# The key blocks' sums on VectorE, the convolution's taps one unit later, and the first MLP products ahead of the last output projection

### Which function is being tuned?

```python
def rmsnorm(x, g):
    xf = x.astype(jnp.float32)
    y = xf * lax.rsqrt(jnp.mean(xf * xf, axis=-1, keepdims=True) + EPS)
    return (y * g.astype(jnp.float32)).astype(x.dtype)
...
# dilated_window_attention(q, k, v, window, dilation, slopes), per block of 128 queries
    scores = jnp.einsum('brnqhe,brnkhe->brnhqk', qb, kw,
                        preferred_element_type=jnp.float32) * (E ** -0.5)
...
    scores = jnp.where(mask[:, None], scores + bias, NEG_INF)
    m = jnp.max(scores, axis=-1, keepdims=True)
    p = jnp.exp(scores - m)
    denom = jnp.sum(p, axis=-1, keepdims=True)      # (B,d,nb,H,q,1)
    o = jnp.einsum('brnhqk,brnkhe->brnqhe', p, vw.astype(jnp.float32))
    o = o / jnp.swapaxes(denom, 3, 4)
...
        shift1, scale1, gate1, shift2, scale2, gate2 = jnp.split(mod, N_MOD, axis=-1)
        h = rmsnorm(x, g_norm_mix[l]) * (1.0 + scale1) + shift1
        proj = h @ w_in[l]
        q, k, v, cb, cc, cx, g_a, g_b = jnp.split(proj, split_pts, axis=-1)
...
        y_attn = o_attn.reshape(B, S, ATTN_OUT_WIDTH).astype(x.dtype) @ w_branch_attn[l]
        u = causal_short_conv(cc * cx, conv_w[l])
        y_conv = (cb * u) @ w_branch_conv[l]
        ba, bb = jnp.split(b_gate[l], 2)
        merged = jax.nn.sigmoid(g_a + ba) * y_attn + jax.nn.sigmoid(g_b + bb) * y_conv
        x = x + gate1 * (merged @ w_out[l])
        h2 = rmsnorm(x, g_norm_mlp[l]) * (1.0 + scale2) + shift2
        x = x + gate2 * (jnp.square(jax.nn.relu(h2 @ w_mlp_in[l])) @ w_mlp_out[l])
    return rmsnorm(x, g_norm_final)
```

### What does the change do?

The addition of the two key blocks' probabilities goes from GpSimd to VectorE, where it is issued for the next pair, between the accumulation of this pair's result and the bias of the scores two pairs on. In the convolution, the second and third tap are issued with unit m = 2 (ahead of its product with cb) in place of m = 1. The two P1 products of the MLP's first step are issued ahead of tile 7's output projection, and their evictions wait for its end; two banks of the turn are skipped for it. The last gate sum of tile 7 and tile 7's flips of kp 0 and 2 go to VectorE. The first load of v's weights waits for the last load of the modulation's weights (wst7) in place of an early one (wst1). In the last group of the MLP's second half, the residual is added in two parts, the first ahead of P3.

```diff
@@ -265,8 +265,10 @@
                     self.pe_flip(E, t - 1)
 
 
+        self.pe_p1(E, 0, 0)
         for i in range(4):
             self.pe_out(E, 7, i)
+        self.turn += 2
         for G in range(4):
             for i in range(8):
                 self.pe_mlp_in(E, G, i)
@@ -454,7 +456,10 @@
             if t == 0:
                 E.wait_ge(self.sem('wo'), 16)
         for half in range(2):
-            b = self.take(E, ('o', t, i, half))
+            if t == 7 and i == 3:
+                b = self.take(E, ('o', t, i, half), self.slot['o', 7, 0, half][0])
+            else:
+                b = self.take(E, ('o', t, i, half))
             for f in range(8):
                 mm = E.matmul(self.psf(b), lhsT=self.mrg[:, f, i * 128:(i + 1) * 128],
                               rhs=self.wo[:, f, half * 512:(half + 1) * 512], start=f == 0, stop=f == 7)
@@ -472,18 +477,30 @@
                                      identity=self.idb)
             mm.then_inc(self.full[b], 1)
 
-    def pe_mlp_in(self, E, G, i):
-
-
-        h = self.hs[G % 2]
+    def pe_p1(self, E, G, i):
+
         if i == 0:
             E.wait_ge(self.sem('hs%d' % (G % 2)), (32, 64, 96, 128)[G])
-        banks = {}
-        for name, wi, hi, bank in (('P1', 0, 0, 'a'), ('P6', 4, 4, 'x'), ('P2', 1, 1, 'a'), ('P7', 5, 5, 'x'),
+        for p in (2 * i, 2 * i + 1):
+            q, c = self.place[p]
+            if G == 0:
+                E.wait_ge(self.sem('w1s'), 4 * q + 4)
+            b = self.take(E, ('P1', G, p))
+            for k in range(4):
+                mm = E.matmul(self.psf(b), lhsT=self.w1t[q][:, 0, k, c * 128:(c + 1) * 128], rhs=self.hs[G % 2][0][:, k, :],
+                              start=k == 0, stop=k == 3, skip_group_check=True)
+            mm.then_inc(self.full[b], 1)
+
+    def pe_mlp_in(self, E, G, i):
+
+
+        h = self.hs[G % 2]
+        if G or i:
+            self.pe_p1(E, G, i)
+        banks = {('a', p): self.slot['P1', G, p][0] for p in (2 * i, 2 * i + 1)}
+        for name, wi, hi, bank in (('P6', 4, 4, 'x'), ('P2', 1, 1, 'a'), ('P7', 5, 5, 'x'),
                                    ('P5', 3, 3, 'y'), ('P4', 2, 6, 'x'), ('P3', 6, 2, 'y')):
             for p in (2 * i, 2 * i + 1):
-                if G == 0 and name == 'P1':
-                    E.wait_ge(self.sem('w1s'), 4 * self.place[p][0] + 4)
                 if i == 0 and hi >= 3 and p == 0:
                     E.wait_ge(self.sem('hT'), 4 * G + (2, 3, 1, 4)[hi - 3])
                 b = self.take(E, (name, G, p), banks.get((bank, p)))
@@ -595,8 +612,6 @@
         for G in range(4):
             for i in range(8):
                 self.act_mlp_in(E, G, i)
-                if G == 0 and 1 <= i <= 2:
-                    self.act_flip(E, 7, (2 * i - 2,))
         for g in range(16):
             b = self.wait_full(E, ('P1', 'o', g))
             if g:
@@ -615,7 +630,7 @@
                 E.wait_ge(self.sem('xo_add'), 4 * g + 4 - r)
             else:
                 E.wait_ge(self.sem('xo_add'), 63)
-                E.wait_ge(self.sem('last'), 2)
+                E.wait_ge(self.sem('last'), 3)
             if g or not r:
                 E.wait_ge(self.sem('sq3'), 2 * g + 1 - r)
             E.activation(out=self.junk2, in_=self.xo[q % 4], func=AF.Square,
@@ -745,13 +760,10 @@
         E.wait_ge(self.sem('var2'), t + 1)
         E.activation(out=sums[:, 4:8], in_=sums[:, 0:4], func=AF.Sqrt).then_inc(self.sem('sd2'), 1)
 
-    def act_flip(self, E, t, kps=range(4)):
-        if t < 7:
-            self.wait_free(E, ('cb', t + 1, 7))
-            E.wait_ge(self.sem('carry'), 8 * t + 16)
-        else:
-            E.wait_ge(self.sem('h2d'), 16 * t)
-        for kp in kps:
+    def act_flip(self, E, t):
+        self.wait_free(E, ('cb', t + 1, 7))
+        E.wait_ge(self.sem('carry'), 8 * t + 16)
+        for kp in range(4):
             b = self.wait_full(E, ('h2', t, kp))
             for kk in range(2):
                 k = kp * 2 + kk
@@ -765,6 +777,8 @@
             b = self.wait_full(E, ('P1', G, 2 * i + s))
             if n:
                 E.wait_ge(self.sem('relu'), 8 * n - 2)
+            else:
+                self.wait_full(E, ('o', 7, 3, 1))
             E.activation(out=self.pv1[s][0], in_=self.psf(b), func=AF.Copy).then_inc(self.free[b], 1)
 
     def act_mlp_in(self, E, G, i):
@@ -849,6 +863,7 @@
             if gp == 0:
                 self.dve_scores(E, 0)
                 self.dve_scores(E, 1)
+                self.dve_sum(E, 0)
             if pm == 0 and 3 <= hi <= 4:
                 self.dve_ada(E, 2 * hi - 2)
                 self.dve_ada(E, 2 * hi - 1)
@@ -866,6 +881,7 @@
                 E.wait_ge(sem('oT'), 8 * (j - 1) + pm // 2 + 1)
                 E.tensor_copy(out=self.acc[:, :, pm * 256:(pm + 1) * 256],
                               in_=self.psf(b).rearrange('p (c t) -> p c t', c=2)).then_inc(free[b], 1)
+            self.dve_sum(E, gp + 1)
             if gp + 2 < 192:
                 self.dve_scores(E, gp + 2)
         for s in range(8):
@@ -888,9 +904,10 @@
         for G in range(4):
             for i in range(8):
                 self.dve_mlp_in(E, G, i)
-                if G == 0 and i in (1, 3, 5):
+                if G == 0 and i in (0, 3, 5):
                     self.dve_w1(E, 6 + i // 2)
                 if G == 0 and 1 <= i <= 2:
+                    self.dve_flip(E, 7, 2 * i - 2)
                     self.dve_flip(E, 7, 2 * i - 1)
                 first = 3 if G else 4
                 if first <= i <= first + 3 and G < 3:
@@ -1003,6 +1020,16 @@
         E.tensor_tensor(out=self.sbt[gp % 3][:, v], in0=self.psf(b)[:, v], in1=self.bias4[hi % 2][:, v],
                         op=ALU.add).then_inc(self.free[b], 1)
 
+    def dve_sum(self, E, gp):
+
+        if gp == 192 or self.pair(gp)[2]:
+            return
+        pt4 = self.PT[gp % 3].rearrange('p (b t q) -> p b t q', b=2, t=2)
+        E.wait_ge(self.sem('pt'), gp + 1)
+        if gp >= 3:
+            self.wait_full(E, ('pv', gp - 3))
+        E.tensor_tensor(out=self.PS[gp % 3], in0=pt4[:, :, 0, :], in1=pt4[:, :, 1, :], op=ALU.add).then_inc(self.sem('ps'), 1)
+
     def dve_pv(self, E, gp):
         hi, qb, s0 = self.pair(gp)
         d = DIL[HEADS[hi][1]]
@@ -1041,13 +1068,13 @@
                 E.wait_ge(sem('carry'), v)
                 E.wait_ge(sem('tap2'), v)
             E.tensor_tensor(out=z[:, 2:514], in0=self.psf(b), in1=self.ccs, op=ALU.mult).then_inc(self.free[b], 1)
+        elif m == 2:
             E.wait_ge(sem('tap0'), v + 1)
             E.scalar_tensor_tensor(out=u, in0=z[:, 1:513], scalar=self.convw[:, c * 3 + 1:c * 3 + 2], in1=u,
                                    op0=ALU.mult, op1=ALU.add).then_inc(sem('tap1'), 1)
             E.wait_ge(sem('tap1'), v + 1)
             E.scalar_tensor_tensor(out=u, in0=z[:, 2:514], scalar=self.convw[:, c * 3 + 2:c * 3 + 3], in1=u,
                                    op0=ALU.mult, op1=ALU.add).then_inc(sem('tap2'), 1)
-        elif m == 2:
             b = self.wait_full(E, ('cb', t, c))
             E.wait_ge(sem('tap2'), v + 1)
             E.tensor_tensor(out=self.yT[:, c, :], in0=self.psf(b), in1=u, op=ALU.mult).then_inc(self.free[b], 1)
@@ -1059,6 +1086,10 @@
         E.tensor_tensor(out=self.sb[s], in0=self.psf(b), in1=self.sb[s], op=ALU.mult).then_inc(self.free[b], 1)
         b = self.wait_full(E, ('ya', t, f))
         E.tensor_tensor(out=self.sa[s], in0=self.psf(b), in1=self.sa[s], op=ALU.mult).then_inc(self.free[b], 1)
+        if t == 7 and f == 7:
+            E.wait_ge(self.sem('mrg'), 63)
+            self.wait_free(E, ('ya', t, f))
+            E.tensor_tensor(out=self.mrg[:, f, :], in0=self.sa[s], in1=self.sb[s], op=ALU.add).then_inc(self.sem('mrg'), 1)
 
     def dve_out(self, E, t):
         sem = self.sem
@@ -1248,17 +1279,21 @@
                 self.dve_f_sum(E, g + 1, i)
         b = self.wait_full(E, ('P4', 'o', g))
         E.tensor_tensor(out=p1, in0=self.psf(b), in1=p1, op=ALU.add).then_inc(self.free[b], 1)
-        b = self.wait_full(E, ('P3', 'o', g))
-        E.tensor_tensor(out=u2, in0=self.psf(b), in1=u2, op=ALU.add).then_inc(self.free[b], 1)
         if g < 15:
+            b = self.wait_full(E, ('P3', 'o', g))
+            E.tensor_tensor(out=u2, in0=self.psf(b), in1=u2, op=ALU.add).then_inc(self.free[b], 1)
             self.dve_f_last(E, g + 1)
         else:
-            xa = self.xo[2]
+            g2, xa = self.g2b[:, 512:1024], self.xo[2][:, 512:1024]
+            E.wait_ge(sem('xo1'), 256)
+            E.tensor_tensor(out=u2, in0=u2, in1=g2, op=ALU.mult).then_inc(sem('last'), 1)
+            E.wait_ge(sem('last'), 1)
+            E.tensor_tensor(out=xa, in0=xa, in1=u2, op=ALU.add).then_inc(sem('last'), 1)
+            b = self.wait_full(E, ('P3', 'o', g))
+            E.wait_ge(sem('last'), 2)
+            E.tensor_tensor(out=u2, in0=self.psf(b), in1=g2, op=ALU.mult).then_inc(self.free[b], 1)
             self.wait_free(E, ('P3', 'o', g))
```

(29 more changed lines are left out.)

### Where does the old version spend its time?

How to read it: one execution, slowest core, us unless ns; L and a number is a source line. 1 busy time by engine, 2 the same in 40 slices (tenths; PEclk the granted TensorE clock), 3 DMA queues, 4 the chain that set the end, 5 groups by cost and what they waited for, 6 DMA issues and landing times.

```text
span 2380.1 us, 36849 instructions; the slowest of 8 cores (2370.6 to 2380.1 us)
## 1 busy us (share of the span) xinstructions
PE 2270.0 (95%) x11386; PEld 1112.1 (47%) x11612; DVE 1252.4 (53%) x1800; ACT 924.9 (39%) x1659; POOL 654.0 (27%) x761
## 2 busy tenths in 40 slices
PE   3999999999998999999999999989999999999998
PEld 3555455555554444444444444434444444444443
DVE  4442256666667352433425243466665676656554
ACT  2552344545551322313132231347788883111111
POOL 0011387512121231323223232330000022444443
PEclk9999999999999999999999999999999999999999
DMA  8974245251246721212122220754333497444442
GB/s 249 266 229 143 74 144 178 67 116 50 63 111 120 155 69 47 71 45 71 56 80 72 69 71 29 176 124 142 99 115 125 101 215 217 166 188 160 185 169 106
DMA packets 106437, 293.50 MB, mean 123 GB/s; under 512 B 8964, under 2 KB 62468, under 8 KB 92936
## 3 DMA queue, kind: packets, MB, share of 16 engines
q1 hardware_dynamic: 87256, 233.46, 29.4%
q0 software_dynamic: 17264, 54.53, 12.8%
q10 hardware_dynamic: 1728, 3.15, 0.5%
HBM read 231.33 MB, written 101.71 MB: 140 GB/s over the span
## 4 chain that ended last, share of the span: by engine, by line
PE 86%; DMA 4%; issue 3%; DVE 3%; ACT 2%; POOL 1%; SPq 1%; DVEq 0%; ACTq 0%; POOLq 0%
PE ps L520 16%; PE ps L494 14%; PE ps L410 13%; PE ps L344 11%; PE ps L426 9%; PE ps L223 6%; PE ps L439 4%; PE ps L459 4%; PE ps L448 2%; DMA big<-w_ada 2%; DVE big L1003 1%; PE ps L370 1%; DMA big<-x 1%; PE ps L385 1%; DMA big<-h2d 1%
## 5 line engine op out<-in xcount | busy, mean ns | idle before, releaser
L494 PE MATMUL ps<-big 128*128 128x512 bf16 x1756 | 388.2, 380 | 12.8 <-ACT big L768 5.1
L520 PE MATMUL ps<-big 128*128 128x512 bf16 x1756 | 385.5, 379 | 4.3 <-DVE big L1234 1.1
L344 PE MATMUL ps<-big 128*128 128x512 bf16 x1484 | 355.1, 381 | 3.0 <-issue 0.4
L410 PE MATMUL ps<-big 128*128 128x512 bf16 x1503 | 335.2, 380 | 1.9 <-issue 0.2
L494 PEld LDWEIGHTS ps<-big 128*128 128x128 bf16 x1792 | 175.2, 98 | 224.9 <-issue 17.4
L520 PEld LDWEIGHTS ps<-big 128*128 128x128 bf16 x1792 | 175.1, 98 | 214.5 <-issue 3.8
L410 PEld LDWEIGHTS ps<-big 128*128 128x128 bf16 x1536 | 149.8, 98 | 178.1 <-issue 1.4
L426 PE MATMUL ps<-big 128*128 128x512 bf16 x1005 | 229.1, 379 | 3.7 <-DVE big L1053 1.9
L344 PEld LDWEIGHTS ps<-big 128*128 128x128 bf16 x1536 | 143.5, 98 | 145.5 <-issue 4.5
L684 ACT ACTIVATE big<-big 128x384 bf16<-128x384 f32 (+1 forms) x192 | 111.8, 583 | 231.5 <-DVE big L1003 229.9
L1016 DVE TENSOR_TENSOR big<-ps,big 128x512 f32<-128x512 f32 x128 | 138.0, 1078 | 86.7 <-PE ps L394 58.0
(11 more groups left out here) (151 smaller groups left out, 2911.1 us busy)
## 6 DMA issues: line engine op xcount, KB each, us to landing
big<-x SPq DMA_DIRECT2D x64, 512.0 KB, 7.0
fd<-big SPq DMA_DIRECT2D x128, 256.0 KB, 3.0
big<-fd SPq DMA_DIRECT2D x32, 1024.0 KB, 7.1
big<-w_ada SPq DMA_DIRECT2D x24, 1024.0 KB, 6.7
x1s<-big SPq DMA_DIRECT2D x32, 512.0 KB, 2.7
big<-x1s SPq DMA_DIRECT2D x32, 512.0 KB, 4.0
out<-big SPq DMA_DIRECT2D x32, 512.0 KB, 2.7
vd<-big POOLq DMA_DIRECT2D x24, 512.0 KB, 6.8
```

The source lines that it names most:

```text
L344: mm = E.matmul(self.psf(b), lhsT=w[:, k, m, :], rhs=self.h_chunk(tc)[:, k, :], start=k == 0, stop=k == 7)
L410: mm = E.matmul(self.psf(b), lhsT=self.wc[c // 4][:, (1, 2, 0)[m], k, (c % 4) * 128:(c % 4) * 128 + 128], rhs=self.hc[t % 2][:, k, :], sta ...
L494: mm = E.matmul(self.psf(b), lhsT=self.w1t[q][:, wi, k, c * 128:(c + 1) * 128], rhs=h[hi][:, k, :], start=first and k == 0, stop=k == 3, s ...
L520: mm = E.matmul(self.psf(b), lhsT=rows[:, j, :], rhs=self.w2t[q][:, c, wi, :], start=first and j == 0, stop=j == 15, skip_group_check=True)
```

### How long did it take before?

| | before |
|---|---|
| time, 3 runs | median 2464.25 us (2381.53 to 2596.8) |
| the profiled execution | 2381.64 us, span 2380.1 us on its slowest core (2370.6 on its fastest) |
| TensorE busy | 2270.0 us, 95% of the span |
| VectorE, ScalarE, GpSimd busy | 1252.4 us (53%), 924.9 us (39%), 654.0 us (27%) |
| chain that ended last | TensorE 86%, DMA 4%, issue 3%, VectorE 3%, ScalarE 2%, GpSimd 1% |
| DMA in the first fortieth of the span | 8 tenths busy, 249 GB/s |
| from 400 to 600 us (attention) | TensorE busy 189.55 us, VectorE 129.82 us, GpSimd 71.12 us of 200 |

### Faster or slower?

Change in run time: +2.0%.

The change made the kernel slower: 2429.22 us median of 4 runs (2425.6 to 2524.26) against 2422.89 us (2379.19 to 2596.8) before; the ratio of the undisturbed runs is 1.0197, with a 95% interval of 1.0183 to 1.0210.

A forecast was written before the change was run, and what follows sets the result against it. TensorE was taken to bound the kernel, busy for 2270.0 of 2380.1 us. Gains of 9 (attention), 6 (step into the MLP), 4 (start) and 2 (end and taps) sum to 21 us: 2361 us from 2381.6, range 2346 to 2382.

The forecast's parts named there:

- The failed step: In attention, VectorE, busy 65% from 400 to 600 us, has room for 22 us of sums: gain 9 of 11 us.
- The size of a sum: In attention, one sum on VectorE takes an estimated 0.2 us, against 670 ns on GpSimd.
- The rival of the prediction: In attention, sums delay the exponential and TensorE 0.4 us in 108 pairs: 43 us lost, 12 won, 2413 us.
- The start: At the kernel's start, v's weights load behind the modulation's: 8 us of transfer moved, half counted, gain 4 us.
- The end and the taps: At the kernel's end and in the convolution: shorter end gains 1 us, later taps 1 us.
- The step into the MLP: Between attention and MLP, P1's matmuls ahead of the output projection cover or shrink TensorE's waits: gain 6 us.

### Why was the prediction wrong?

It forecast 21 us of gain (2361 us); the kernel lost 2%. The main cause is the move of the key blocks' sums to VectorE, where they were held up by GpSimd's other work: with the sums alone put back on GpSimd the kernel took 2374.7 us, 0.9959 of the kernel before, against 1.0197 with the whole change. In attention, to the first gate matmul, the move cost 56.4 us (mean of the eight cores): 42.3 came back when GpSimd's modulation operations were made to wait for each sum, 7.9 more with a better place of the sum in VectorE's order, and 6.2 stayed.

- **The failed step** is that VectorE, busy for 65% of a stretch of attention, has room for 22 us of sums, so that 9 of the 11 us go which TensorE waited for GpSimd's. A busy share tells that an engine has time, not that an operation may run when it is due. TensorE's waits for the sums rose from 11.0 to 61.9 us. Two mechanisms were missed.
- **A collision with GpSimd, the larger one.** GpSimd's own sum stood in one order with its modulation operations and kept them to some two a pair. With the sum gone they ran in bursts, back to back, and VectorE's sum, both of whose inputs lie in SBUF, stood still for up to 11.6 us in the middle of them, while VectorE's operations on PSUM data among the same bursts took their usual 0.65 to 0.69 us. With GpSimd's operations made to wait for each pair's sum, no sum took over 0.9 us, and 42.3 us of the loss went. Waits of TensorE were 28.6 us of it; the rest is put down to the clock, which behind the long waits was granted at 0.67 and 0.60 on average over 26 and 25 us, and at 1.00 from 300 to 400 us with the collisions gone. The Trainium skill, "SBUF — State Buffer", section "Who interferes with whom", says that a VectorE instruction with two SBUF inputs contends with a GpSimd instruction that reads SBUF. Its section "Summary: rules for kernel authors" adds that the one that issues second is then blocked until the first finishes. The trace agrees on which operations are held up, but not on how long: 11.6 us is about a dozen instructions of GpSimd, none of which took over 1.53 us. The prediction had no rival of this kind.
- **A place behind a wait.** In the heads that begin a merge the sum stood behind a product that waits about 2 us for ScalarE's reciprocal, and TensorE waited up to 1.9 us for it 23 times, 33.3 us in all once the collisions were gone. On GpSimd the sum had an order of its own and did not know of this wait. With the sum moved ahead of that product alone, 7.9 us came back; moved ahead of all work in every pair it cost 14.9 us more (2404.7 and 2405.2 us against 2387.9 to 2391.7), since it then waited for the next exponential itself.
- **The size of a sum** was taken as 0.2 us, from an addition of eight times the width. Undisturbed it took 0.29: 0.09 too little in each, which is not what went wrong.
- **The rival of the prediction**, in which each of 108 sums holds up the exponential and TensorE by 0.4 us, gave 2413 us. It was near in time by luck, on another road: 28 pairs were late, four of them by 4.6 to 9.5 us. What it describes, a sum that holds up the exponential, is seen when the sum stands first in every pair, and may be the 6.2 us that stayed.
- **The start** (forecast 4 us, from the load of v's weights put behind those of the modulation): v's first matmul came 4.7 us sooner. Right. TensorE then waits 6.6 us for v's weights, which bounds what can be had there.
- **The end and the taps** (1 us each, from the residual added in two parts and the second and third tap issued one unit later): from the last matmul to the end of the span 10.5 us became 9.9; from the first to the last matmul of the gates 788.0 us became 786.7. Right in size, though no run took either alone.
- **The step into the MLP** (forecast 6 us, from the first P1 products put ahead of the last output projection): nothing came. From tile 7's last gate matmul to the last of the MLP's first half it took 423.2 us before and 423.9 after, and TensorE's waits there were 13.8 us and 13.6. The P1 products were done in time, but VectorE stands in its order at the sums of the operands, which wait for a load issued at 1605.97 and usable at 1622.04 us; four sums of 1.23 us and the evictions that free PSUM banks follow, and TensorE, with most of the short waits merged into one of 8.3 us, sets off again at 1630.20. The load's landing was the last to arrive before the change too (VectorE waited for it until 1576.65 us, 19.9 us behind the last gate matmul; 19.1 after). Work put ahead of a wait does not shorten it when the wait ends at a load. This is read from the two traces; no run took the load apart.

### What carries over to other kernels?

Before moving an operation to an engine with idle time, look at what it will stand behind in that engine's order, and at which memory it reads while its neighbours run: the idle share answers neither. An operation that is taken off an engine also takes its wait with it: the sum had kept GpSimd's other work to some two operations a pair, and when it left, that work ran in bursts. And when an edit clears a wait, look for the same microseconds under another name before counting them.

### What did the hardware show that was not expected?

A VectorE addition with both inputs in SBUF that takes 0.29 us can be held for a whole series of GpSimd operations (11.6 us on the slowest core, 12.65 on another), not for one. Each of the eight cores had three sums of 6.75 us or more, and all 24 ended within 0.02 us of the start of an addition of GpSimd's that directly followed another addition, at the end of a run in which its multiplications and additions took turns. Later in the first of these series, from 281 to 295 us and as dense, the same sums got through in 0.28 to 1.10 us; what lets one through and not the other stays open. The granted clock fell to 1.2 GHz in the matmuls that followed a wait of 9.5 us (634 ns for 379), and was back at 1.00 in the stretch from 336 us on.
